# A transformer layer on eight cores: softmax reciprocals on another engine, five weight conversions at another place, projection fronts in other slots

**Trace summary.** How to read it: one execution, slowest core, us unless ns; L and a number is a source line. 1 busy time by engine, 2 the same in 40 slices (tenths; PEclk the granted TensorE clock), 3 DMA queues, 4 the chain that set the end, 5 groups by cost and what they waited for, 6 DMA issues and landing times.

```text
span 4079.0 us, 54242 instructions; the slowest of 8 cores (4050.6 to 4079.0 us)
## 1 busy us (share of the span) xinstructions
PE 3781.1 (93%) x19261; PEld 1680.6 (41%) x19261; DVE 1247.5 (31%) x2320; ACT 1491.4 (37%) x2671; POOL 257.3 (6%) x275
## 2 busy tenths in 40 slices
PE   2599999999969999899999999999999999999998
PEld 1244444333323333344444444444444444444443
DVE  2237775111222332571222221223221322223113
ACT  1257776888757777431110121102110221012101
POOL 0001010100000000370000000000000000000000
PEclk8799999999989999999999999999999999999999
DMA  9927996986998999537554565557555665456553
GB/s 182 172 87 148 160 165 116 170 137 107 128 130 141 160 141 153 194 140 268 154 177 146 174 227 165 165 146 226 175 175 150 180 218 177 153 171 224 152 151 129
DMA packets 227693, 666.26 MB, mean 163 GB/s; under 512 B 53176, under 2 KB 149912, under 8 KB 168168
## 3 DMA queue, kind: packets, MB, share of 16 engines
q1 hardware_dynamic: 120184, 463.40, 37.4%
q0 software_dynamic: 107248, 199.40, 31.0%
HBM read 741.49 MB, written 125.89 MB: 213 GB/s over the span
## 4 chain that ended last, share of the span: by engine, by line
PE 77%; DMA 6%; ACT 5%; DVE 5%; issue 3%; another core or an unknown queue 2%; POOL 1%; DVEq 0%; SPq 0%; ACTq 0%; POOLq 0%
PE ps L752 27%; PE ps L769 26%; PE ps L614 6%; PE ps L630 5%; PE ps L663 4%; PE ps L535 3%; PE ps L638 2%; DMA big<-w_mod 2%; ACT big L984 2%; DVE big L1061 1%; ACT big L817 1%; PE ps L530 1%; DMA x1s<-big 1%; PE ps L793 1%
## 5 line engine op out<-in xcount | busy, mean ns | idle before, releaser
L752 PE MATMUL ps<-big 128*128 128x512 bf16 x5120 | 1108.8, 380 | 6.7 <-DMA big<-wsc 6.7
L769 PE MATMUL ps<-big 128*128 128x512 bf16 x4864 | 1053.2, 379 | 9.6 <-DVE big L1436 9.6
L752 PEld LDWEIGHTS ps<-big 128*128 128x128 bf16 x5120 | 501.6, 98 | 613.1 <-issue 10.8
L769 PEld LDWEIGHTS ps<-big 128*128 128x128 bf16 x4864 | 474.9, 98 | 580.8 <-issue 11.9
L984 ACT ACTIVATE big<-ps,big 128x1024 bf16<-128x1024 f32 x584 | 631.0, 1113 | 187.4 <-PE ps L614 184.4
L1025 ACT ACTIVATE big<-ps 128x512 f32<-128x512 f32 x320 | 191.1, 597 | 1174.5 <-PE ps L752 1171.6
L1436 DVE TENSOR_TENSOR big<-big 128x512 bf16<-128x512 f32 x320 | 220.7, 692 | 811.4 <-ACT big L1025 811.4
L614 PE MATMUL ps<-big 128*128 128x512 bf16 x1168 | 351.6, 383 | 34.2 <-ACT big L984 33.0
L535 PE MATMUL ps<-big 128*128 128x512 bf16 x1600 | 364.8, 383 | 1.4 <-issue 1.4
L630 PE MATMUL ps<-big 128*128 128x512 bf16 x1168 | 349.2, 381 | 7.1 <-ACT big L963 6.6
L663 PE MATMUL ps<-big 128*128 128x512 bf16 x1280 | 314.1, 386 | 11.0 <-DMA big<-mixs 11.0
(11 more groups left out here) (135 smaller groups left out, 2203.2 us busy)
## 6 DMA issues: line engine op xcount, KB each, us to landing
big<-wsc SPq DMA_DIRECT2D x320, 1024.0 KB, 6.2
wsc<-w_ff POOLq DMA_DIRECT2D x32, 2048.0 KB, 40.5
big<-xs SPq DMA_DIRECT2D x48, 1024.0 KB, 12.0
big<-x1s POOLq DMA_DIRECT2D x36, 1024.0 KB, 13.7
big<-w_mod POOLq DMA_DIRECT2D x32, 1024.0 KB, 28.0
x1s<-big SPq DMA_DIRECT2D x20, 1024.0 KB, 6.0
big<-w_mod POOLq DMA_DIRECT2D x8, 2048.0 KB, 22.9
ys<-big POOLq DMA_DIRECT2D x16, 1024.0 KB, 6.9
```

The costliest lines, as they stand in the source:

```text
L752: m = e.matmul(PSB[j], lhsT=half_v[i % 5][:, kc, j * 128:(j + 1) * 128], rhs=uT2[:, 8 * h + kc, :], start=(h == 0 and kc == 0), stop=(h == ...
L769: m = e.matmul(PSB[4 + t], lhsT=hT[:, q * 8 + kc, t * 128:(t + 1) * 128], rhs=half_v[i % 5][:, kc, :], start=(q == 0 and kc == 0), stop=(q ...
```

**Timings so far.**

| what | value |
|---|---|
| device time, median of 3 runs | 4064.26 us (4064.24 to 4085.75) |
| profiled execution, its own time | 4080.51 us |
| its span, slowest core (all cores) | 4079.0 us (4050.6 to 4079.0) |
| TensorE products busy | 3781.1 us, 93% of the span |
| ScalarE, VectorE, GpSimd busy | 1491.4, 1247.5, 257.3 us |
| chain that ended last | 77% TensorE, 6% DMA, 5% ScalarE, 5% VectorE, 3% issue |
| feed-forward half slice, median from issue to landing | 6.2 us |

**Task.**

```python
u    = (layer_norm(x) * (1 + scale1) + shift1)          # shift, scale, gate = silu(c) @ w_mod + b_mod
q, k, v, p = split(u @ w_in)                            # q, k: RMS norm, rotary on latent tokens
keys, vals = concat(k_ctx, k), concat(v_ctx, v)
attn = softmax(q @ keys.T * 128 ** -0.5) @ vals         # 8 query heads, 2 key heads, head size 128
mix  = concat(attn, pool_mixer(p)) @ w_out
x1   = layer_norm(ALPHA * x + gate1 * mix) * ln1_g + ln1_b
u2   = (layer_norm(x1) * (1 + scale2) + shift2)
f    = square(relu(u2 @ w_ff1)) @ w_ff2                 # D = 2048, D_FF = 8192
x2   = layer_norm(ALPHA * x1 + gate2 * f) * ln2_g + ln2_b
```

**Change tried.** The reciprocal of the sums is taken by one VectorE instruction in blocks 0 to 18; block 19 keeps the two ScalarE functions. In attention 17 conversions are issued instead of 22: the second one of blocks 10, 12, 14, 16 and 18 is dropped and the later ones move up. The last five are issued in the feed-forward, at its product tiles 1, 9, 17, 25 and 33. The front of a tile of the other half stands one slot earlier in pass 1.

```diff
--- before.py
+++ after.py
@@ -95,7 +95,7 @@
 
 F_AT, F_ST = [32, 33, 34, 35], [-5, -4, 32, 33]
 for _i, _t in enumerate(SEQ):
-    _s = FIRST_G[_i] - (4 if is_own(_t) else 5)
+    _s = FIRST_G[_i] - (4 if is_own(_t) else 6)
     if _i >= 1:
         _s = max(_s, F_AT[-1] + 1)
     F_AT.append(_s)
@@ -149,6 +149,7 @@
 
 X_BUF = [_j % 2 for _j in range(13)] + [2, 3, 1, 0, 2, 3, 1]
 X_USE = [X_BUF[:_j].count(X_BUF[_j]) for _j in range(N_JOB)]
+ACT_REC0 = 19
 N_CONV1 = 10
 TAIL = list(range(N_B - JOB_B0, N_JOB))
 MIX_BLK = [4] * 4 + [8] * 4 + [12] * 4 + [4] * 4 + [16] * 4
@@ -965,11 +966,7 @@
         def act_reciprocal(e, b, hd, bank):
             k = 2 * b + hd
             e.wait_ge(s_sb, k + 1)
-            if k >= 1:
-                e.wait_ge(s_nm, k)
-            else:
-                for i in range(4):
-                    e.wait_ge(d_qs[i], 16 * 10)
+            e.wait_ge(s_nm, k)
             e.activation(out=rcp, in_=PSB[bank], func=AF.Ln).then_inc(s_rs, 1)
             e.wait_ge(s_rs, k + 1)
             e.activation(out=rcp, in_=rcp, func=AF.Exp, scale=-1.0).then_inc(s_re, 1)
@@ -985,7 +982,7 @@
                 if c == 0 and b > 0:
                     act_values_out(e, b - 1)
                 for u, kind, a in TASKS[b]:
-                    if kind == "sel" and c == u + 2:
+                    if kind == "sel" and c == u + 2 and a[0] >= ACT_REC0:
                         act_reciprocal(e, a[0], a[1], 7)
                 if j >= 0 and c == 2:
                     act_ln_root(e, j)
@@ -1266,7 +1263,17 @@
 
         def dve_normalise(e, b, hd, bank):
             k = 2 * b + hd
-            e.wait_ge(s_re, k + 1)
+            if b >= ACT_REC0:
+                e.wait_ge(s_re, k + 1 - 2 * ACT_REC0)
+            else:
+                e.wait_ge(s_sb, k + 1)
+                if k >= 1:
+                    e.wait_ge(s_nm, k)
+                else:
+                    for i in range(4):
+                        e.wait_ge(d_qs[i], 16 * 10)
+                e.reciprocal(out=rcp, in_=PSB[bank]).then_inc(s_rs, 1)
+                e.wait_ge(s_rs, k + 1)
             e.wait_ge(s_pve, k + 1)
             ctx = BLK[b]["ctx"]
             if hd == 0 and count_like(b) > 0:
@@ -1547,10 +1554,13 @@
             for h in range(13, 16):
                 load_mod(e, h)
 
+            k = N_CONV1
             for z in range(11):
                 for y in range(2):
-                    e.wait_ge(s_S, U_BEG[JOB_B0 + z] + (4, 22)[y])
-                    load_conv(e, N_CONV1 + 2 * z + y)
+                    if y == 0 or z % 2 == 0:
+                        e.wait_ge(s_S, U_BEG[JOB_B0 + z] + (4, 22)[y])
+                        load_conv(e, k)
+                        k += 1
                     if z < 8:
                         load_mod(e, 16 + 2 * z + y)
 
@@ -1569,6 +1579,9 @@
             e.dma_start(out=gate2, in_=modr[0:1, 20 * 512:24 * 512].to_broadcast([128, D])).then_inc(d_g2, 16)
             e.dma_start(out=tab_g, in_=ln2_g.to_broadcast([128, D])).then_inc(d_t2, 16)
             e.dma_start(out=tab_b, in_=ln2_b.to_broadcast([128, D])).then_inc(d_t2, 16)
+            for k in range(27, 32):
+                e.wait_ge(s_f1, 8 * (k - 27) + 1)
+                load_conv(e, k)
             for m in range(5):
                 if m > 0:
                     for t in range(4):
```

**Forecast.** TensorE was taken to set the end in attention and the feed-forward; conversions -18, reciprocals -12, fronts -6 and feed-forward +8 us sum to -28 us, 4036 us, 8 times in 10 between 4005 and 4072 us.

**Outcome.** The kernel now needs 0.89% more time.

The changed kernel is slower: its time is 1.0089 times that of before, with a 95% interval of 1.006 to 1.0118. The five executions of each kernel behind this ratio have a mean of 4068 us before and 4104 us after, so the loss is some 36 us.

What follows compares the result with a forecast made beforehand.

Steps and rivals of the forecast that it cites:

- an even spacing should give back a part: -6 us: Fronts: ScalarE's scaling holds TensorE's transposes 40.3 us in 20 waits; evenly spaced fronts were to save 6 us.
- Conversions, "-18 us": Attention: five conversions fewer and earlier modulation loads were to remove most of TensorE's 35.4 us wait for modulation weights: -18 us.
- Reciprocals, "-12 us": Attention: without ScalarE's Ln and Exp per head, a third to half of TensorE's 33.0 us exponential waits goes: -12 us.
- the 5 us that I allowed: Attention: VectorE's reciprocal costs nothing below about 5 us, as two sums stand four units, 7 us, apart.
- The feed-forward, "+8 us": Feed-forward: five conversions in its first 115 us slow the weight slices and eat the lead of five buffers: +8 us.
- The way to the slower side that I named: Feed-forward: weight slices at 11 to 14 us stall TensorE 40 to 50 us, lower clock after, 4090 us; slower: 0.11.
- The other three terms together, -22 us: Conversions -18 us and reciprocals -12 us in attention, and +8 us in the feed-forward; the fronts' term left out.

Runs made afterwards that it cites:

- kernels with the same attention: The kernel before and those with only the fronts, only the statistics slot or only the transposes slot moved; attention lasts 924.2, 912.1, 910.8 and 919.5 us.

**Why the prediction was wrong.**

The forecast was 4036 us, a gain of 28 us; measured was a loss of 0.89% (0.6 to 1.2%), some 36 us. Main cause: the front of the other half's tiles stands one slot earlier in pass 1, and TensorE asks for the scaled tile before ScalarE, which waits for VectorE's statistics, has it. With this one edit alone the kernel took 1.019 times its time (1.0152 to 1.0228), and pass 1 ended at 780.1 us in place of 719.1; with everything but this edit it took 0.9957 (0.9942 to 0.9971).

- The failed step: "an even spacing should give back a part: -6 us". I read 40.3 us of waits of TensorE's transposes for ScalarE's scaling and took the uneven spacing of the fronts for their cause. What counts is how late the scaled tile is when TensorE comes to its transposes. The edit moves both halves of the front, so three slots still lie between statistics and transposes; but VectorE reaches the statistics later against TensorE's work, behind its work on the queries. They ended 1.57 us before TensorE's last product group ahead of the transposes, and end 0.13 us after it with the edit; the copy of the keys stands in ScalarE's queue between them and the scaling. So TensorE's two neighbouring waits of a round grew from 0.3 and 1.6 us to 1.8 and 2.2 us, 2.1 us more, and the operations behind them ran partly at the lower clock level, which they seldom did before: some 2.4 us more (16 transposes in 1.87 for 1.05 us, then 5.1 for 3.5 us to the end of the product group behind them). The rounds are 4.5 us longer, 14 of them 63 us by the timelines, 61 us by the stage. With only the transposes moved pass 1 ended later still, at 793 us or more, and the time was 1.0256 (1.0161 to 1.0351); with only the statistics moved nothing was lost, 1.0017 (0.9998 to 1.0036). That the loss divides into waits and clock in about equal parts is read from one round; no run separates them.
- Conversions, "-18 us": the waits went as forecast. With them alone moved no core waited for modulation weights any more, where the kernel before waited 8 to 35 us (18 us in the mean of the cores), and the time was 0.9948 (0.9929 to 0.9966), 14 to 29 us less, the feed-forward's loss already in it. But the cause is not theirs alone: with only the reciprocals moved and all 22 conversions in attention these waits were gone too, so the two gains could not simply be added.
- Reciprocals, "-12 us": the exponentials' wait fell by more than forecast, from 33.0 to 9.8 us, and the reciprocal of 3.35 us stayed under the 5 us that I allowed (414 units took 711 us, not 740, still some 7 us for four). What I left out is that VectorE is in order: where it waits for a residual tile, the reciprocal and the PSUM bank wait with it. TensorE's waits for the reciprocal were 17 to 24 us with the reciprocals alone changed, and the time was 1.0005 (0.9972 to 1.0039). With the conversions moved as well these waits fall to 2 to 14 us. Whether the reciprocals then bring something isn't settled: 0.9957 with both and 0.9948 with the conversions alone overlap, and the 13 us by which attention is shorter in the profile are no more than kernels with the same attention differ by.
- The feed-forward, "+8 us": it was 13 to 15 us by the stages, 11 to 13 of them in the first product, by another way than forecast. Half slices beside a conversion did land later, after 11.2 us instead of 5.2, but the five buffers carried that; the time is one wait for the last conversion, up to 12.8 us with everything but the fronts changed and up to 15.3 us with the conversions alone, at the first product of the second matrix.
- The way to the slower side that I named, weight slices that starve TensorE, did not happen, though the slices landed as late as it said. The forecast rested on no row that shows how the engines' work lies in the slots of pass 1, and there the loss was.
- The other three terms together, -22 us, come near the 12 to 24 us gained with everything but the fronts. That is in part luck: the conversions alone gave that much and the reciprocals nothing that the times show.

The sum by the stages: +61 us in pass 1, -43 in attention (-35 against the mean of four kernels with the same attention), +11 and +2 in the feed-forward, +31 to +39 us, against 36 measured.

**What to carry to other kernels.**

In a software pipeline whose engines run in order, moving a stage one slot is not a matter of spacing: list for the new slot what each engine has queued ahead of it, and what of it the consumer asks for. Count a wait together with its neighbours: here 1.8 and 2.2 us with 0.4 us of work between them lowered the clock in every round, where a single 2.2 us mostly did not. Work moved to an engine "with room" inherits that engine's waits; look at what it stands for, above all DMAs, and not at its busy share alone, and prefer to relieve that DMA first. Two gains that remove the same wait are not to be added.

**What the runs showed of the hardware.**

- VectorE's reciprocal of 128 x 512 float32 from PSUM takes 3.34 to 3.36 us, against 0.69 us for a product of the same size; ScalarE's Ln and Exp together take 1.23 us. The Trainium skill ("VectorE: DVE Perf Modes", "First, the fixed hardware budget") says that the reciprocal is an iterative divide with a repeat count of 8; the trace agrees that it is several times the plain pass, 4.9 times here.
- Between 300 and 700 us of pass 1, a wait of 1.61 us in each round, at times with up to 0.5 us more just before it, went with a granted clock of 0.98, and 14 waits of up to 2.2 us, one in a round, with 0.99 (the products behind 2 of the 12 between 340 and 690 us were slowed). Pairs of 1.8 and 2.2 us with 0.38 us of transposes between them went with 0.89, the operations behind them slowed in every round, and 12 waits of 5.3 to 5.7 us with 0.92.
- With five conversions of 22 taken out of attention and nothing else changed, the median landing of those left fell from 53.9 to 21.9 us (core 0, 720 to 1616 us), that of the modulation weights from 31.3 to 14.5 us, while the share of both DMA queues together fell from 94% to 80%: near a full DMA share, a small part of the load was most of the delay.
